# Vector 5 of the modulation behind the first attention, half of the first z output among the compressed branch's turns, and the gates' biases in VectorE's first step

### Which function is being tuned?

```python
def adaln_norm(x, c, g, w_ada, b_ada):
    mod = jax.nn.silu(c) @ w_ada + b_ada
    shift, scale, gate = jnp.split(mod, 3, axis=-1)
    h = rms_norm(x, g) * (1.0 + scale[:, None, :]) + shift[:, None, :]
    return h, gate[:, None, :]

def nsa_mixer(h, w_in, pe_k, pe_v, ck_w1, ck_w2, cv_w1, cv_w2, w_out):
    u = h @ w_in
    ...
    k_cmp = compress(k_c, pe_k, ck_w1, ck_w2)      # silu(blocks @ w1) @ w2
    v_cmp = compress(v_c, pe_v, cv_w1, cv_w2)
    s_cmp = jnp.einsum('btghd,bngd->btghn', q_plain, k_cmp) * scale
    p_cmp = masked_softmax(s_cmp, cmask[None, :, None, None, :])
    o_cmp = jnp.einsum('btghn,bngd->btghd', p_cmp.astype(v_cmp.dtype), v_cmp)
    ...
    o = gates[..., 0:1] * o_cmp + gates[..., 1:2] * o_slc + gates[..., 2:3] * o_win
    return (o.reshape(B, T, ATTN_WIDTH) * jax.nn.silu(z)) @ w_out

for i in range(2):                                 # the first block's layers
    h, gate = adaln_norm(x, c, norm_g[i], ada_w[i], ada_b[i])
    x = x + gate * y                               # y: nsa_mixer or dilated_mixer of h
# the second block: mod = silu(c) @ w_ada + b_ada, nine parts, the same use
```

### What was edited?

Vector 5's four units move behind the first attention: they travel ahead of the last two units of nsa_out's output 1, VectorE's eight steps follow its splits for nsa_out, and TensorE sums the vector inside output 1. For each gate, a row of bias goes by DMA into partition 0 of a tile whose other partitions are zero; VectorE's first step adds that tile, and TensorE's sum is one product of 512 columns in place of eight of 128. TensorE does 24 of nsa 4's 48 steps in two portions around the compressed branch's turns, and 12, 4, 4 and 4 behind the scores in place of 24, 8, 8 and 8. A new count (`ready_count`) follows the changed order.

```diff
@@ -114,7 +114,34 @@
 FIRST_CONST = 2 * P + 2
 ADA_ON_PE = (3,)
-
+ADA_ORDER = (0, 1, 2, 3, 4, 6, 7, 8, 9, 5, *range(10, 30))
+
+
+def ready_count(n):
+
+    return ADA_ORDER.index(n) + 1
+
+
+def acc_slot(n):
+
+    return 2 if n == 5 else n % SUMS
+
+
+def summed_count(n):
+
+    return sum(a not in ADA_ON_PE for a in ADA_ORDER[:ready_count(n)])
+
+
+
+def is_gate(n):
+
+    return n % 6 >= 4
+
+
+def ada_source(A, n):
+
+    layer = min(n // 6, 2)
+    return layer, 512 * (n - 6 * layer)
...
@@ -137,8 +165,13 @@
                     consumer = "pe" if key[i] in ADA_ON_PE else "ada"
                 elif kind in ("beside", "beside_more"):
-                    consumer = "ada" if key[i][0] == "ada" else "split"
+                    consumer = "split" if key[i][0] != "ada" else "pe" if key[i][1] in ADA_ON_PE else "ada"
                 slot = len(self.units) % RING
+                if consumer == "ada":
+                    n = key[i][1] if kind in ("beside", "beside_more") else key[i] if kind == "ada_mix" else key[1]
+                    if is_gate(n) and n not in self.gate_at.values():
+                        self.gate_at[len(self.units)] = n
+                        self.slot_total[slot] += 16
                 self.slot_total[slot] += 16 * len(dmas)
                 self.arrive.append(self.slot_total[slot])
...
@@ -256,11 +289,15 @@
                              for i, c in enumerate((ck, cv))]
     s += [gemm("nsa", 2, w, 1024, 512, both), ada(4), kw_gates]
-    s += [gemm("nsa", 0, w, 0, 512, both), ada(5), first_cmp]
+    s += [gemm("nsa", 0, w, 0, 512, both), first_cmp]
     s += [gemm("nsa", 1, w, 512, 512, both), second_cmp]
     s += [gemm("nsa", 4, w, 1792, 512, act), ada(6), ada(7)]
     s.append(beside([(("nsa", 5), w, 2304)], range(8, 10), 2))
-    s += [gemm("nsa_out", j, o, 512 * j, 512, gated) for j in range(2)]
+    lots = {("nsa_out", j): column_units([(o, 512 * j, 512)], 512, KC) for j in range(2)}
+    lots["ada", 5] = ada(5)[2]
+    order = [(("nsa_out", 0), range(4)), (("nsa_out", 1), range(2)), (("ada", 5), range(4)), (("nsa_out", 1), range(2, 4))]
+    s.append(("beside_more", [key for key, part in order for _ in part],
+              [lots[key][i] for key, part in order for i in part], {("nsa_out", j): gated for j in range(2)}))
     lots = {n: iter(ada(n)[2]) for n in range(10, 14)}
...
@@ -454,10 +492,10 @@
         cols_ready = sem("cols_ready")
         c_ready = sem("c_ready")
+        bias_cleared = sem("bias_cleared")
         ada_summed = sem("ada_summed")
         mod_ready = sem("mod_ready")
         dve_chain = sem("dve_chain")
-        act_chain = sem("act_chain")
         x_half, x_full = sem("x_half"), sem("x_full")
         x_scaled = sem("x_scaled")
@@ -685,16 +723,20 @@
             dve, link = nc.vector, chain["dve"]
             u = plan.outputs["ada", n][1][kk // CHUNKS]
-            acc = ada_acc[:, n % SUMS, :]
-            if n >= SUMS and kk == 0 and n - SUMS not in ADA_ON_PE:
-                dve.wait_ge(ada_summed, n - SUMS + 1 - sum(a < n - SUMS for a in ADA_ON_PE))
+            acc = ada_acc[:, acc_slot(n), :]
+            if kk == 0:
+                earlier = [a for a in ADA_ORDER[:ready_count(n) - 1] if acc_slot(a) == acc_slot(n) and a not in ADA_ON_PE]
+                if earlier:
+                    dve.wait_ge(ada_summed, summed_count(earlier[-1]))
             k = kk % CHUNKS
             if k == 0:
             c = (0 if n < 12 else KC) + kk
             s = c_act[:, c:c + 1]
-            if kk == 0:
+            if kk == 0 and is_gate(n):
+                ins = dve.scalar_tensor_tensor(acc, w, s, gate_bias, ALU.mult, ALU.add)
+            elif kk == 0:
                 ins = dve.tensor_scalar(acc, w, s, None, ALU.mult)
             else:
...
@@ -727,20 +768,16 @@
             pe.wait_ge(ada_units, plan.units[units[-1]][2] + 1)
             if n >= SUMS:
-                pe.wait_ge(mod_ready, TOGETHER[n][0] if n in TOGETHER else n)
-            acc = ada_acc[:, n % SUMS, :]
+                first = TOGETHER[n][0] if n in TOGETHER else n
+                pe.wait_ge(mod_ready, ready_count(4) if n == 5 else ready_count(first) - 1)
+            acc = ada_acc[:, acc_slot(n), :]
             sums = sum_columns(n)
             if n % 6 < 4:
                                    start=True, stop=True)
             else:
-                for c in range(4):
-                    r = 4 * n + c
-                    mm = pe.matmul(bank[6][:, c * P:(c + 1) * P], ones, acc[:, c * P:(c + 1) * P],
-                                   start=True, stop=False)
-                    mm = pe.matmul(bank[6][:, c * P:(c + 1) * P], bias_pick(r), rows[0:120, 2, :],
-                                   start=False, stop=True)
+                mm = pe.matmul(bank[6][:, :], ones, acc, start=True, stop=True)
             mm.then_inc(ada_summed, 1)
...
@@ -781,7 +815,7 @@
             else:
                 last = TOGETHER[n][-1] if n in TOGETHER else n
-                dve.wait_ge(ada_summed, last + 1 - sum(a < last for a in ADA_ON_PE))
+                dve.wait_ge(ada_summed, summed_count(last))
             half = slice(4 * (part % 2), 4 * (part % 2) + 4)
             bias = cols[:, 2, 4 * n:4 * n + 4]
...
@@ -991,6 +1025,8 @@
             last, first = plan.outputs[RESIDUALS[layer], 1][1], plan.outputs[NORMED[layer]][1]
             stream_to("dve", last[-1])
+            if layer == 0:
+                ada_collect_up_to(10)
             residual_tile_dve(dve, layer, 0)
             row_scale_dve(dve, layer, 0, link)
@@ -1033,7 +1069,9 @@
             first = gemm_steps(pe, *NORMED[layer], from_lhs, f"norm{layer + 1}", 512, by_tile=4, hi_first=True)
             tile = 3 * KC
-            for _ in range(6 * (kc_total - KC) + tile + TURN_BEHIND[0]):
+            for i in range(6 * (kc_total - KC) + tile + TURN_BEHIND[0]):
+                if layer == 0 and i == 8:
+                    ada_sum(pe, 5)
                 next(last)
             if layer == 1:
@@ -1363,8 +1401,7 @@
             read_turns("dve", "ks", lambda b: ksT.rearrange("p g t -> p (g t)"), [0])
             stream_to("dve", plan.outputs["nsa", 1][1][3])
-            ada_collect_up_to(6)
-            stream_end["dve"] = plan.outputs["nsa", 1][1][-1]
+            stream_end["dve"] = plan.outputs["nsa", 4][1][1]
             rope_parts(dve, ("nsa", 1), lambda tt: gemm_bank("nsa", 1, tt)[:, :], 8)
             stream_end["dve"] = None
...
@@ -1383,7 +1420,6 @@
             ins.then_inc(hidden_spread, 1)
             read_turns("dve", "qp", lambda b: qpT[:, 2 * b:2 * b + 2, :].rearrange("p c t -> p (c t)"), range(2, 4))
-            stream_to("dve", plan.outputs["nsa", 4][1][1])
             dve.wait_ge(cmp_kv_done, 1)
             for odd in range(2):
@@ -1479,7 +1515,9 @@
             turned_left_dve(dve, "nsa_o", range(2, 4))
             stream_ahead("dve", "nsa_out", 0)
-            ada_collect_up_to(10)
+            for kk in range(KC):
+                ada_beside(5, kk)
+            ada_collect_up_to(9)
         def await_rotation(act, j, tt):
@@ -1514,7 +1552,7 @@
             for j in range(2):
-                stream_end["act"] = plan.outputs["nsa", 1][1][-1]
+                stream_end["act"] = (plan.outputs["nsa", 1][1][-1], plan.outputs["nsa", 4][1][1])[j]
                 for tt in range(TT):
                     await_output(act, "nsa", j, tt)
@@ -1530,7 +1568,6 @@
             hidden_rows(1)
             read_turns("act", "qp", lambda b: qpT[:, 2 * b:2 * b + 2, :].rearrange("p c t -> p (c t)"), range(2, 4))
-            stream_to("act", plan.outputs["nsa", 4][1][1])
             read_turns("act", "qr", lambda b: qrT[:, 2 * b:2 * b + 2, :].rearrange("p c t -> p (c t)"), range(4))
             stream_to("act", plan.outputs["nsa", 4][1][3])
@@ -1642,7 +1679,7 @@
                 pe.wait_ge(blocks_ready, kv + 1)
-                pe.wait_ge(mod_ready, 5 + kv)
+                pe.wait_ge(mod_ready, ready_count(4))
                 for u, unit in enumerate(plan.outputs["cmp", kv][1]):
                     await_unit(pe, unit)
@@ -1682,12 +1719,11 @@
             pe.wait_ge(rope_done, 4)
             turn_keys("kw", kw2)
-            some(steps, 24)
-            pe.wait_ge(hidden_act, 1)
-            ada_sum(pe, 5)
             for _ in steps:
                 pass
             hidden_parts(1)
+            steps = gemm_steps(pe, "nsa", 4, from_lhs, "norm0", 512)
+            some(steps, 12)
             n = G * NCMP
@@ -1721,12 +1758,11 @@
                                    start=True, stop=True)
             mm.then_inc(cmp_scored, 1)
-            steps = gemm_steps(pe, "nsa", 4, from_lhs, "norm0", 512)
-            some(steps, 24)
+            some(steps, 12)
             pe.wait_ge(cmp_exp, 1)
             turn(pe, "pc", 0, [(p_cmp[:, tt, HG * g:HG * g + HG, :].rearrange("p h n -> p (h n)"), P, HG * NCMP,
                                 (2 * tt + g) * P) for tt in range(TT) for g in range(G)])
-            some(steps, 8)
```

(50 more changed lines are left out.)

### What did one profiled run look like?

The page is one execution under the profiler, slowest core; times in us unless marked ns, Lnnn a source line. Parts: engine busy times, 40 slices in busy tenths (PEclk is TensorE's granted clock), DMA queues, the critical chain, the costliest instruction groups (busy, mean ns, idle before and its releaser), DMA issues. The chain is left out here.

```text
span 1237.7 us, 19929 instructions
## 1 busy us (share of the span) xinstructions
PE 1135.5 (92%) x7662; PEld 954.1 (77%) x7662; DVE 874.1 (71%) x1458; ACT 549.9 (44%) x989; POOL 152.3 (12%) x109
## 2 busy tenths in 40 slices
PE   6878899899898899999989999898988998999997
PEld 5657677777677688888878877787878876888886
DVE  5866798589786699965489946847576656855554
ACT  1333366433363634344477754433141435434542
POOL 0010131122331100000000002104033021000011
PEclk9988899999899999999999999998989999999999
DMA  8875343378654399976455552751102144955452
GB/s 321 288 269 196 112 136 121 109 227 293 219 190 137 106 325 328 342 241 187 153 173 178 169 186 90 249 189 36 37 1 72 59 152 153 318 186 185 160 199 69
DMA packets 143513, 221.63 MB, mean 179 GB/s; under 512 B 10855, under 2 KB 66747, under 8 KB 143291
## 3 DMA queue, kind: packets, MB, share of 16 engines
q1 hardware_dynamic: 140512, 216.37, 53.2%
q10 hardware_dynamic: 2907, 4.00, 0.9%
HBM read 219.28 MB, written 1.05 MB: 178 GB/s over the span
## 5 line engine op out<-in xcount | busy, mean ns | idle before, releaser
L533 DVE TENSOR_TENSOR w_parts<-ring,w_parts 128x1024 fp32r<-128x1024 f32 (+2 forms) x276 | 341.9, 1275 | 90.6 <-ACT w_parts L528 89.8
L528 ACT CAST w_parts<-ring 128x1024 fp32r<-128x1024 f32 (+2 forms) x288 | 290.0, 1036 | 259.6 <-PE bank L576 70.6
L574 PE MATMUL bank<-w_parts,lhs_hi 128*128 128x512 f32 (+2 forms) x960 | 385.2, 402 | 13.6 <-ACT w_parts L528 9.2
L576 PE MATMUL bank<-w_parts,lhs_lo 128*128 128x512 f32 (+2 forms) x960 | 377.2, 393 | 0.0
L589 PE MATMUL bank<-w_parts,lhs_hi 128*128 128x512 f32 (+2 forms) x960 | 266.6, 394 | 18.1 <-DVE w_parts L533 18.1
L589 PEld LDWEIGHTS bank<-w_parts,lhs_hi 128*128 128x128 f32 x960 | 180.4, 191 | 58.8 <-DVE w_parts L533 25.2
L574 PEld LDWEIGHTS bank<-w_parts,lhs_hi 128*128 128x128 f32 x960 | 184.3, 192 | 51.8 <-issue 13.2
L576 PEld LDWEIGHTS bank<-w_parts,lhs_lo 128*128 128x128 f32 x960 | 184.3, 192 | 32.3 <-issue 0.2
L704 DVE SCALAR_TENSOR_TENSOR ada_acc<-ring,c_act,ada_acc 128x512 f32<-128x512 f32 x203 | 168.7, 831 | 13.3 <-DMA ring<-in_ada_w 3.0
L574 PE MATMUL bank<-w_parts,up_hi 128*128 128x512 f32 x176 | 68.7, 390 | 0.0
L576 PE MATMUL bank<-w_parts,up_lo 128*128 128x512 f32 x176 | 68.5, 389 | 0.0
(11 more groups left out here) (359 smaller groups left out, 1455.6 us busy)
## 6 DMA issues: line engine op xcount, KB each, us to landing
ring<-in_w_ffn_up SPq DMA_DIRECT2D x176, 256.0 KB, 4.2
ring<-in_w_ada SPq DMA_DIRECT2D x72, 512.0 KB, 4.9
ring<-in_ada_w SPq DMA_DIRECT2D x48, 512.0 KB, 4.9
ring<-in_w_ffn_down SPq DMA_DIRECT2D x44, 512.0 KB, 4.6
ring<-in_w_in SPq DMA_DIRECT2D x44, 512.0 KB, 4.5
ring<-in_dil_w_in SPq DMA_DIRECT2D x32, 512.0 KB, 4.6
ring<-in_nsa_w_in SPq DMA_DIRECT2D x20, 512.0 KB, 4.6
ring<-in_w_in SPq DMA_DIRECT2D x20, 416.0 KB, 4.2
```

The costliest lines, as they stand in the source:

```text
L528: eng.copy(hi, raw).then_inc(hi_ready, 1)
L533: eng.tensor_tensor(lo, raw, hi.bitcast(F32), ALU.subtract).then_inc(lo_ready[who], 1)
L574: pe.matmul(b, x_hi, w, start=(k0 + k == 0), stop=False)
L576: mm = pe.matmul(b, x_lo, w, start=False, stop=False)
```

### How long did it take before?

| | before |
|---|---|
| median of 3 runs | 1241.46 us |
| the profiled execution's own time | 1239.51 us |
| its span | 1237.7 us |
| PE busy | 1135.5 us (92%) |
| PE weight load busy | 954.1 us (77%) |
| DVE busy | 874.1 us (71%) |
| ACT busy | 549.9 us (44%) |
| POOL busy | 152.3 us (12%) |
| mean granted TensorE clock | 0.977 |
| granted clock, 80 to 100 us | 0.83 |
| granted clock, 120 to 130 us | 0.84 |
| DMA share, 80 to 100 us | 0.84 |
| DMA share, 200 to 220 us | 0.50 |

### What happened to the run time?

New time over old: 0.9873, so faster.

The kernel took 1225.67 us, the median of 4 runs (1221.48 to 1228.31), against 1241.38 us for the kernel before on the same chip. The ratio is 0.9873, with a 95% interval from 0.9841 to 0.9904; by the medians it is 15.7 us less. The forecast was 1227 us, between 1219 and 1237.

What follows compares the result with a forecast made beforehand. The prediction took TensorE to set the pace almost everywhere, with transfers the bound before the first attention. Its terms, 5 + 2 + 7 + 3 - 2 = 15 us less, gave 1227 us, between 1219 and 1237.

Steps and rivals of the forecast that it cites:

- The early term: Before the first attention: vector 5's transfers no longer delay TensorE's weights, 5 of 5.85 us of waits, plus 2 for the clock.
- the clock: After the waits before the first attention: the clock, granted at 0.83 from 80 to 100 us, falls less far, 2 us.
- The gates' sums: At ten gates: one product of 512 columns saves 0.9 us each; waits hide some of 9 us, about 7 arrive.
- The early z output: Between the compressed branch's turns: z products fill TensorE's waits such as the 2.50 us one; counted as 3 us won.
- The cost of the late place: Behind the attention: vector 5's eight VectorE steps, 6.3 us, mostly fit a 5.74 us gap; with its sum 2 us lost.
- The rival: Attention bound by VectorE loses the early gain, late vector delays residual and splits by 6.3 us: about 1245 us; slower: 0.04.

### Why was the prediction right, and where its steps were not?

**The main cause is vector 5's move.** Its four transfers and VectorE's eight steps no longer stand in front of the compression products. The forecast of 1227 us was met, with 1225.67 measured. With vector 5 moved alone the kernel took 1228.45 us against 1240.9 us, 12 of the 15.7 us that the whole change brings. The prediction had 5 us for it, 7 us early less 2 us late. From the first compression product to the second TensorE needed 26.33 us before and 14.25 after, and 14.25 with that part alone.

**The early term was mis-sized and half explained.** The prediction counted 5 us of three waits for transfers and 2 us for the clock, 7 in all; the stretch between the two compression products became 12.1 us shorter. The waits were 7.2 us (2.04, 1.86, 1.95, and a fourth of 1.37 us for a copy of ScalarE behind them, which was not counted). Vector 5's own sum on TensorE, 1.7 us, left this stretch. The rest, 12.1 - 7.2 - 1.7 = 3.2 us, is what the products at the lower clock had cost: TensorE's busy time in the stretch fell by 4.9 us, from 19.10 to 14.25, and the granted clock was 0.66 from 80 to 90 us before and 1.00 after. As the cause the prediction named the transfers alone. They are one of two, and each brings most of the delay by itself. With the four transfers put back into the kernel after and none of VectorE's work, the stretch took 21.57 us and the kernel 1233.54. With eight steps of VectorE put back and no transfer, it took 22.21 us and the kernel 1233.85: VectorE's splits started at 80.30 us in place of 73.84, TensorE waited 1.64 us for them, and then 3.53 us for ScalarE's copy behind the rotation. The two delays, 7.3 and 8.0 us, run side by side for the most part: in the kernel before, with both, it was 10.4 us without the sum, not 15.3. Against 26.33 us before, a stretch freed of one of them alone is 4 to 5 us shorter; only a change that moves both gets the 12 us.

**The gates' sums were sized rightly where they are seen.** The new form adds the bias in VectorE's first step and sums with one product of 512 columns in place of eight of 128. The prediction took 0.9 us for each gate; in the first feed-forward part one takes 1.78 us before and 0.87 after. As the sum of ten it took 7 us. With this part alone the kernel was 4 us faster by the medians (1236.89 against 1240.9), with an interval of 1 to 6 us. So the term was too high, by 3 us by the medians and by about half a microsecond at least. The traces show where it goes: in the part that holds eight of the ten gates, TensorE was on the mean 8 us less busy in the five profiled kernels with the new sums than in the three with the old ones, but 4 us more idle. The prediction let waits hide 2 of 9 us. What makes the 4 us of waits, and how much of them is scatter between traces, stays open.

**The early z output brought nothing.** The prediction counted 3 us from filled waits. Alone it made 1238.79 us of 1240.9, within its interval of no change (ratio 0.9959 to 1.0019); with z put back at its old place in the kernel after, the time was 1223.32 us, not to be told from 1225.67. The step that failed is that a filled wait of TensorE is time won. The wait of 2.50 us shrank to 0.61, but TensorE then waited 2.71 us for VectorE behind the scores, where it had not waited before. Its idle time from the second compression product to the attention was 4.9 us in four kernels with z at its old place, and 6.0 and 5.8 us in the whole change and with the early z alone. VectorE's chain through the compressed branch sets the pace there: with the early z alone, the products ahead of its links made its first copy wait 2.97 us in place of 1.88, and opened a gap of 3.30 us in front of the next. The prediction saw VectorE nearly full, and fewer steps left behind the scores, and still counted the waits.

**The cost of the late place was smaller than counted.** The prediction gave 2 us for vector 5 behind the attention. From the first turn of the attention's output to the norm's first turn it took 29.94 us before and 30.55 after, 0.6 us. VectorE had 5.74 us idle just there, and the eight steps took 6.4 us (from 210.74 to 217.2). TensorE's busy time there rose by 1.0 us, about the vector's own sum, and its waits didn't grow. The rival, in which the attention eats up the early gain and the kernel takes 1245 us, didn't come about.

**What the clock took.** The profiled run of the kernel after lost 3.2 us between the second compression product and the attention, and 2.4 us in the attention's stretch. Of the first, 1.1 us is the idle time of the early z; 2.1 us are busy time, at a granted clock of 0.86 against 0.90. Of the second, 2.2 us are busy time, at 0.93 against 0.95. The busy-time differences can't be put down to a part of the change. The first stretch took 34.46 and 37.53 us in two kernels with the same work in it and the same idle time, at a granted clock of 0.90 and 0.82. The second took 69.5 us also with vector 5 at its old place (the early z alone), against 67.23 in the kernel before.

**The total was met by luck in part.** The errors cancel: 5 us too little for the early term, against 3 us too much for z, about 3 us too much for the gates, and a late cost that was 1.4 us too high.

### What carries over to other kernels?

When a piece of work that isn't needed yet stands in front of a bottleneck, list everything that it occupies: its transfers, its place in the ring, the in-order engine that it passes through. Each of these can hold up the next stage by most of the whole delay. Here taking away one alone would have shortened the stretch by 4 to 5 us and moving both shortened it by 12, more than the waits that the profile names. Before an idle stretch of one engine is filled, look whether the work goes in front of what another engine's chain is waiting for, and compare the engine's idle time over the whole stretch, not the one wait.

### What did the hardware show that was not expected?

The granted clock differs between executions, of one kernel too: over 26 executions of the kernel before on one chip the mean lay between 0.967 and 0.976, and the times between 1235.01 and 1246.06 us. A stretch in the middle differs between kernels that do the same work there. At the end of the attention TensorE is busy 7.94 us of 10 in both kernels, and the product-heavy stretch that follows runs at full clock before and partly at half clock after. Before (window, length, busy us and instructions of PE, PEld, DVE, ACT and POOL, then the granted clock, the DMA share and GB/s):

```profile
190.00:200.00 10.00, 7.94 (x65) 6.31 (x64) 9.79 (x31) 7.09 (x28) 3.60 (x2) 1.00 0.34 115
200.00:210.00 10.00, 10.00 (x63) 8.82 (x63) 7.45 (x11) 7.79 (x11) 1.26 (x1) 1.00 0.24 66
```

After:

```profile
180.00:190.00 10.00, 7.94 (x66) 6.52 (x65) 9.79 (x30) 7.10 (x27) 3.60 (x2) 1.00 0.32 111
190.00:200.00 10.00, 10.00 (x47) 8.82 (x47) 5.04 (x10) 5.43 (x7) 1.27 (x1) 0.66 0.20 54
```

It was 0.70 from 200 to 210 us with the early z alone. Comparing two single traces can thus show 2 to 3 us in a stretch that a change doesn't touch. No kernel was profiled twice, so how much of this one kernel's stretch would scatter by itself is not shown. The Trainium skill says in "TensorE: Matmul & The Clock Gate", section "What's actually happening", that the number of slow products at a kernel's start differs from run to run; between these kernels the traces show such a difference in the middle of the work too.
